# Layer-norm vectors of the last two normalisations: one row loaded and spread by TensorE, instead of a broadcast load

**Trace summary.** The page is one execution under the profiler, slowest core; times in us unless marked ns, Lnnn a source line. Parts: engine busy times, 40 slices in busy tenths (PEclk is TensorE's granted clock), DMA queues, the critical chain, the costliest instruction groups (busy, mean ns, idle before and its releaser), DMA issues.

```text
span 1125.3 us, 12636 instructions
## 1 busy us (share of the span) xinstructions
PE 1025.7 (91%) x5102; PEld 445.3 (40%) x5102; DVE 259.0 (23%) x566; ACT 149.3 (13%) x271; POOL 10.4 (1%) x24
## 2 busy tenths in 40 slices
PE   6999869999999999999999659999999999998995
PEld 5998653333333333333333433333333333332231
DVE  4656752111111111111101551111111111111114
ACT  6545420000000000000001121000000000000001
POOL 1000000000000000000000000000000000000000
PEclk9999877999999999999999879999999999999998
DMA  9736594999999999999999989999999999999994
GB/s 360 286 119 256 213 366 187 423 421 421 421 421 422 420 422 421 420 421 420 423 420 415 418 362 418 421 421 421 420 422 421 420 422 420 421 421 421 421 420 173
DMA packets 62556, 432.22 MB, mean 384 GB/s; under 512 B 6967, under 2 KB 8263, under 8 KB 11292
## 3 DMA queue, kind: packets, MB, share of 16 engines
q1 hardware_dynamic: 60780, 425.41, 91.8%
q0 software_dynamic: 1712, 5.92, 1.3%
HBM read 430.24 MB, written 1.06 MB: 383 GB/s over the span
## 4 chain that ended last, share of the span: by engine, by line
PE 75%; DMA 15%; DVE 7%; issue 1%; ACT 1%; SPq 1%; DVEq 0%
PE bank L842 50%; DMA ring<-w_up_dram 14%; PE bank L824 5%; PE bank L548 5%; PE bank L874 4%; PE bank L566 3%; PE bank L567 2%; PE bank L568 2%; DVE xT L1501 2%; DVE small L1381 1%; DVE x_sb L1387 1%; DVE x_sb L1395 1%; PE bank L932 1%; SPq L451 1%; DMA ring<-x_T_dram 0%
## 5 line engine op out<-in xcount | busy, mean ns | idle before, releaser
L842 PE MATMUL bank<-ring,arena 128*64 128x512 f32 x2048 | 454.6, 598 | 12.6 <-DMA ring<-w_up_dram 10.7
L842 PEld LDWEIGHTS bank<-ring,arena 128*64 128x64 f32 x2048 | 143.3, 137 | 319.0 <-issue 291.1
L842 PE MATMUL bank<-ring,xT 128*64 128x512 f32 x1024 | 226.8, 595 | 0.0
L1495 DVE TENSOR_TENSOR xT<-xT,bank 128x512 f32<-128x512 f32 x32 | 22.0, 688 | 498.1 <-PE bank L842 498.1
L842 PEld LDWEIGHTS bank<-ring,xT 128*64 128x64 f32 x1024 | 70.7, 137 | 133.2 <-issue 126.0
L874 PE MATMUL bank<-xT,arena 64*128 64x512 f32 x256 | 63.6, 615 | 28.7 <-DVE xT L1501 28.7
L1144 ACT ACTIVATE xT<-bank 128x512 f32<-128x512 f32 x32 | 19.1, 597 | 494.0 <-PE bank L842 493.9
L961 ACT ACTIVATE arena<-bank 128x512 f32<-128x512 f32 (+3 forms) x71 | 34.0, 480 | 327.7 <-PE bank L824 285.6
L1501 DVE COPY xT<-bank 128x512 f32<-128x512 f32 x32 | 22.1, 692 | 213.0 <-PE bank L842 213.0
L824 PE MATMUL bank<-x_sb,arena 128*64 128x512 f32 x272 | 67.7, 620 | 0.0
L874 PEld LDWEIGHTS bank<-xT,arena 64*128 64x128 f32 x256 | 22.0, 186 | 72.0 <-DVE xT L1501 56.9
(11 more groups left out here) (191 smaller groups left out, 599.2 us busy)
## 6 DMA issues: line engine op xcount, KB each, us to landing
ring<-w_gate_dram SPq DMA_DIRECT2D x128, 1024.0 KB, 26.0
ring<-w_up_dram SPq DMA_DIRECT2D x128, 1024.0 KB, 26.0
ring<-w_down_dram SPq DMA_DIRECT2D x128, 1024.0 KB, 26.0
ring<-w_in_units_dram SPq DMA_DIRECT2D x12, 1024.0 KB, 13.7
ring<-w_out_units_dram SPq DMA_DIRECT2D x4, 1024.0 KB, 4.7
ln_par<-ln_g_dram POOLq DMA_DIRECT2D x4, 512.0 KB, 6.6
ln_par<-ln_b_dram POOLq DMA_DIRECT2D x4, 512.0 KB, 7.5
ring<-x_T_dram SPq DMA_DIRECT2D x2, 512.0 KB, 4.6
```

What stands on the lines that cost most here:

```text
L842: last = mm(dst[SLOTS * h:SLOTS * (h + 1), :], lhs[:, k % 4, SLOTS * (k // 4):SLOTS * (k // 4 + 1)], ring[:, slot, D * kk + HALF * h:D * k ...
L1495: v.tensor_tensor(hidden, silu_g, bank[5][:, :], ALU.mult).then_inc(h_ready, 1)
```

**Old kernel.**

| what | us |
| --- | --- |
| median of 3 runs | 1128.42 (1127.11 to 1128.9) |
| the profiled execution | 1127.72 |
| its span | 1125.3 |
| TensorE matmul busy | 1025.7 (91%) |
| VectorE busy | 259.0 (23%) |
| ScalarE busy | 149.3 (13%) |
| DMA | 432.22 MB, mean 384 GB/s |

**Computes.**

```python
def layer_norm(x, g, b):
    mu = jnp.mean(xf, axis=-1, keepdims=True)
    var = jnp.mean(jnp.square(xf - mu), axis=-1, keepdims=True)
    return ((xf - mu) * lax.rsqrt(var + LN_EPS) * g + b).astype(x.dtype)
...
for layer in range(DEPTH):
    ...                                   # mix = attention pair (layer 0) or pooling (layer 1)
    x = layer_norm(ALPHA * x + mix, ln_g[layer, 0], ln_b[layer, 0])
    ffn = grouped_moe(x, w_router, router_bias, w_gate[layer], w_up[layer], w_down[layer])
    x = layer_norm(ALPHA * x + ffn, ln_g[layer, 1], ln_b[layer, 1])
```

**Change tried.** The broadcast loads of normalisations 2 and 3 (four transfers that write 512 KB each) become loads of one row of 4 KB each into partition 0 of the same place. In the routing of each layer, after the logits, TensorE multiplies a row of ones (one partition by 128) with each half of the scale row and then of the bias row into banks 6 and 7; ScalarE copies each product from PSUM to ln_par on all partitions, after the sigmoid and ahead of the seeds. The bias products wait for the copies of the scale products, the count products wait for the last copy, and normalisations 2 and 3 wait for the copies instead of the load.

```diff
--- before.py
+++ after.py
@@ -390,6 +390,7 @@
         scattered = sem("scattered")
         pooled_psum, pool_scaled = sem("pooled_psum"), sem("pool_scaled")
         mixed, seeded = sem("mixed"), sem("seeded")
+        row_psum, row_copied = sem("row_psum"), sem("row_copied")
 
         block = ctx.enter_context(nc.Block())
 
@@ -527,6 +528,12 @@
                 for n, a in enumerate(("ln_g", "ln_b")):
                     pool.dma_start(ln_par[:, i % 2, n, :], A[a][layer, which].partition_broadcast(P)).then_inc(ln_in[i], 16)
 
+            def load_ln_rows(i):
+
+                layer, which = divmod(i, 2)
+                for n, a in enumerate(("ln_g", "ln_b")):
+                    pool.dma_start(ln_par[0:1, i % 2, n, :], A[a][layer, which:which + 1, :]).then_inc(ln_in[i], 16)
+
             pool.wait_ge(gla_o_psum, NT)
             load_ln(0)
             load_ln(1)
@@ -534,7 +541,7 @@
             pool.dma_start(pool_scale_sb, A["pool_scale"][0].partition_broadcast(P)).then_inc(pool_in, 16)
             for i in (2, 3):
                 pool.wait_ge(x_ready, NT * (i - 1))
-                load_ln(i)
+                load_ln_rows(i)
 
 
         @block.tensor
@@ -886,6 +893,16 @@
                                   start=k < 4, stop=k >= 4)
                     last.then_inc(parts_psum, 1)
 
+                def spread_rows(layer):
+
+                    pe.wait_ge(ln_in[2 + layer], 32)
+                    for n in range(2):
+                        for h in range(2):
+                            if n:
+                                pe.wait_ge(row_copied, 4 * layer + h + 1)
+                            mm(bank[6 + h][:, :], ones[0:1, :], ln_par[0:1, layer, n, HALF * h:HALF * (h + 1)],
+                               start=True, stop=True).then_inc(row_psum, 1)
+
                 def fold_logits(t):
 
                     pe.wait_ge(parts_ready, NT * layer + t + 1)
@@ -900,11 +917,13 @@
                 pe.wait_ge(T_dve, 1 + 3 * layer)
                 partial_logits(1)
                 fold_logits(1).then_inc(logits_psum, 1)
+                spread_rows(layer)
 
                 pe.wait_ge(routed_ready, layer + 1)
                 mm(bank[5][:, 0:NE], rank_tri, routed[:, 0, :], start=True, stop=True)
                 mm(bank[5][:, NE:2 * NE], ones, routed[:, 0, :], start=True, stop=False)
                 mm(bank[5][:, NE:2 * NE], rank_tri, routed[:, 1, :], start=False, stop=True).then_inc(rank_psum, 1)
+                pe.wait_ge(row_copied, 4 * (layer + 1))
                 mm(bank[6][:, 0:NE], ones, routed[:, 0, :], start=True, stop=False)
                 mm(bank[6][:, 0:NE], ones, routed[:, 1, :], start=False, stop=True).then_inc(count_psum, 1)
                 first = first_turn * NE + layer
@@ -1130,6 +1149,10 @@
                 copy_parts(NT * layer + 1)
                 act.wait_ge(logits_psum, layer + 1)
                 fn(affinity.rearrange("p t e -> p (t e)"), bank[4][:, 0:2 * NE], ACT.Sigmoid).then_inc(aff_ready, 1)
+                for n in range(2):
+                    for h in range(2):
+                        act.wait_ge(row_psum, 4 * layer + 2 * n + h + 1)
+                        copy(ln_par[:, layer, n, HALF * h:HALF * (h + 1)], bank[6 + h][:, :]).then_inc(row_copied, 1)
                 for t in range(NT):
                     seed_residual(t, NT * (2 * layer + 1))
                 copy_gathered(first_turn * NE + layer)
@@ -1374,7 +1397,10 @@
 
             def layer_norm(i, summed_of):
 
-                dve.wait_ge(ln_in[i], 32)
+                if i < 2:
+                    dve.wait_ge(ln_in[i], 32)
+                else:
+                    dve.wait_ge(row_copied, 4 * (i - 1))
                 for t in range(NT):
                     dve.wait_ge(*summed_of(t))
                     for h in range(2):
```

**Outcome.** Run time stayed within half a per cent, up by 0.24%.

The changed kernel takes 1131.47 us (median of 8 runs, 1127.97 to 1132.95), the kernel before 1127.9 us (8 runs, 1127.1 to 1130.05). The ratio is 1.0024 with a 95% interval of 1.0012 to 1.0035: slower, by 3.6 us between the medians and by 1.4 to 3.9 us according to the interval. Run again in another job the same code took 1132.45 us against 1128.55, ratio 1.0032 (1.0021 to 1.0043). The profiled execution took 1129.79 us and is on the quick side of the runs; its span is 1127.9 us.

What follows compares the result with a forecast made beforehand. Expert stages were taken to set the time, TensorE and DMA limiting in turns. Plus 2 less 1.5 us in layer 0 and plus 1 less 1 in layer 1 made about +0.5 us: 1128.9 us, range 1124.5 to 1133.5.

Steps and rivals of the forecast that it cites:

- What limits the kernel: Expert stages set the time, TensorE and DMA limiting in turns; after routing, what counts is when TensorE frees the first unit.
- Removed transfers worth nothing: Routing of both layers: 2 MB fewer SBUF writes, about 5 us of transfer, gain nothing because the ring is full.
- Cost of a product: TensorE ahead of the ranks: each of four products takes 1.84 us at the low clock or 0.86 at the high one.
- The delays of the ranks: Ranks at the low clock: 4 us late in layer 0, 2 us late in layer 1; at the high clock not late.
- The clock: Routing: products may raise the 0.50 clock; half realised, this gives back 1.5 us in layer 0 and 1 in layer 1.
- The way to the other side: Routing of both layers: the clock rises early, making the time about 1124 us; a faster kernel had chance 0.2.
- The case given the best chance: Whole kernel: time within 0.2% of the kernel before, chance 0.48.

**Why the prediction came near and one of its steps missed.**

**The main cause.** The four products stand on TensorE ahead of the ranks and take 7.19 us per layer, while TensorE had been free there for only 5.3 us. Measured from the logits, the ranks came 3.0 and 2.3 us late in layer 0 (two traces) and 1.7 us late in layer 1. By the time the first expert starts, the ring of weights is full and DMA stands still until that expert frees a unit (0 and 14 GB/s just before it in the two layers of the changed kernel, 421 in the expert stages), and DMA sets the end of each layer; so a late first expert is a late end. With each product issued twice the kernel took 1145.13 us instead of 1131.47, just the 2 x 6.83 us that the products took longer. With half of the products, which fit into the free time, it took 1127.99 us against 1128.3 for the kernel before. The kernel as changed took 3.6 us more than before, and 3.9 in a second job.

The start of the first expert accounts for the loss. From the last logits product to that start, added over both layers, the traces show 28.96 us before the change and 32.91 and 32.65 after it, 4.0 and 3.7 more. With each product doubled it was 18.1 more (16.8 measured), with half of the products nothing (nothing measured), with the row loads alone 0.4 (nothing measured), with the products in layer 1 alone 1.4 (1.0 between the medians). ScalarE's four copies ahead of the seeds aren't the cause: with all of them in place and the products fed from 128 partitions, the kernel was faster than the one before.

**What limits the kernel: right.** The prediction took the stretch from routing to the first freed unit as the only place where the change counts. The kernel with each product issued twice confirms it, one for one.

**Removed transfers worth nothing: right.** It gave the 2 MB of broadcast writes no worth, since the ring is full in both routings anyway. With the row loads kept and the products and copies left out, the time was 1128.03 us against 1128.3, ratio 0.9998 (0.9987 to 1.0009), which leaves no room for the 5 us of transfer. The reason is a little too short for layer 1: there DMA still moved 392 GB/s from 660 to 670 before the change, and the ring was full only shortly before the first expert freed a unit.

**Cost of a product: right.** It estimated 1.84 us each at the low clock from the gather, 7.4 us for four; they took 7.19. The delays of the ranks at that clock were put at 4 us in layer 0 and 2 in layer 1; they measured 3.0 or 2.3 and 1.7. Layer 0 was put too high by 1 to 1.7 us. In part the rows were there sooner after the logits than assumed: the products began 1.9 and 1.1 us behind the start of the last logits product (164.56 to 166.41, 163.48 to 164.61), with 2.2 us in the estimate (163.8 to 166). The rest is the 0.2 us that the products were quicker, and rounding up from 3.7.

**The clock: wrong, and this is the step that failed.** The prediction took "the new products keep TensorE busy" as a reason for the granted clock to rise, counted it as half realised, and so halved the delays to 2 and 1 us and took off another 1.5 us in layer 0 and 1 us in layer 1. The products of one partition left the clock at 0.50, the 1.2 GHz level, in every trace, even when they filled 14.02 us back to back. The gather behind them, foreseen at 1.72 us with the rise, took 3.25 us in layer 0 and 3.68 in layer 1, in the second trace 3.68 and 3.33. Without any rise the delays alone count: 6 us by the prediction's figures, 4.0 to 4.7 us by the measured ones (3.0 or 2.3 and 1.7), against a loss of 3.6 to 3.9 us and a forecast of 0.5. What was given back by the clock came later and by chance: in one trace of the changed kernel it was high when the first expert of layer 0 began (13.95 us for its first 64 pieces), and that layer had moved as many weights by 195 us as before; in the other it was low (16.77 us), and 0.8 MB were missing. With the products in layer 1 alone, layer 0 is that of the kernel before, and there too one trace shows 13.96 us and the other 16.81.

The Trainium skill, in TensorE: Matmul & The Clock Gate, section "What's actually happening", says that the default state is throttled and "activity releases the throttle". The doubled products were activity by the busy column, 13.00 of 13.00 us, and released nothing, so here the measurement decides: the busy column alone doesn't foretell the clock. The same page, section "Part 3: Packing small matmuls — row/col tiling", says that a matmul with K<128, which takes its input from fewer than 128 partitions, leaves most of the array idle. The same four products fed from 128 partitions ended with the clock at its high level. That the idle part of the array is the reason is a reading of the two together, and no run shows it by itself.

**The way to the other side: priced somewhat low, with its condition missing.** The strongest case against was an early rise in both layers and about 1124 us, 4.4 us under the kernel before. It didn't happen in this kernel. A rise, late in the products, came when they ran over 128 partitions with zero weights on 127 of them: 5.83 and 6.28 us for the products, 1.94 us for each gather, and 1122.17 us against 1128.3, 6.1 us less, ratio 0.9946 (0.9929 to 0.9962).

**Range.** 1131.47 us lies in the range of 1124.5 to 1133.5. The case given the best chance, within 0.2%, was narrowly missed: the kernel was slower by 0.24%, which is the case that had a chance of 0.32, though the interval of 0.12 to 0.35% reaches below 0.2, and the 1128.9 us forecast was 2.6 us short, on the side that the missing rise explains. That the forecast came so near is in part luck. Its reckoning with the clock took 5.5 us off its delays, and those delays were 1.3 to 2 us too large; the two errors offset each other in part. With no rise at all its own delays would have given 1134.4 us, outside the range.

Left open: how the loss divides between the layers. The first experts start 2.2 and 2.3 us late in layer 0 and 1.7 and 1.4 us late in layer 1, but with the products in layer 1 alone the ratio was 1.0004 (0.999 to 1.0018), too wide to confirm a share. Nor was it tried whether the rise with 128 partitions comes from the stationary side (the weights held in the array) or from the moving side (the data that stream through it). The runs don't show either where 2.4 of the 6.1 us come from that the wide products gained over the kernel before: their first experts started only 3.7 us sooner, both layers together.

**What to carry to other kernels.**

Work that is put into an engine's idle time is free up to the length of that idle time and costs one for one beyond it, when the stretch gates a prefetch ring that is already full: with 5.3 us free in each of two layers, two products (3.8 us) cost nothing, four (7.2 us) cost 3.6 us in both layers together, and eight (14 us) 17 us. Bytes taken off a saturated DMA bring nothing if the ring then only stands full for longer. And when matmuls are used as filler to keep TensorE's clock up, look at the granted clock and not at the busy share: the same products took the kernel to 1131.47 us when fed from one partition and to 1122.17 us when fed from 128.

**What the runs showed of the hardware.**

- Matmuls that read one partition left the granted clock at 0.50 for 14.02 us of uninterrupted work, in both layers. With 128 partitions and the same columns it rose within 5.83 and 6.28 us, to 1.00 in the windows behind them.
- Zero weights on 127 of 128 partitions were no hindrance to that rise; the data streamed against them were not zero.
- A pass of 512 columns in float32 took as long from one partition as from 128: 1.06 us in the products, 1.08 in the gather, at the low level. Four products, two passes each, take 7.19 us, 1.80 each; the gather's eight passes take 3.68 us, since they run two at a time.
- In the routing of layer 0 the loads of one 4 KB row landed 4.6 and 5.4 us after their issue, the 512 KB broadcasts of the same vectors in the kernel before 6.1 and 7.1 us. At the end of layer 0, beside the stream of weights, it was 4.8 and 4.9 us against 8.1 and 11.3.
